# Mixer C of a bidirectional encoder: the 16-column tail chunk joined to the chunk before it in two-bank PSUM tiles

## The chip, the cores and the metric

The kernel runs on one Trainium2 chip, as the same program on all 8 cores. Each core computes one sequence of the prompt batch and one eighth of the sample sequence, with a few columns of overlap, and the cores do not talk to each other. The metric is the time on the device in microseconds (us) of the slowest core. A profile shows one execution on the slowest core; its engines are PE (TensorE matmul), PEld (TensorE weight load), DVE (VectorE), ACT (ScalarE), POOL (GpSimd) and SP (SyncE, which issues transfers here).

## What is computed

Two layers, each a mixer and a gated feed-forward block, with RMS normalisation ahead of each and residual adds. The first mixer is spatial gating plus a Fourier transform; the second is mixer C, which the change is about (D_C = 1024):

```python
def dwconv3(x, w, b):
    xp = jnp.pad(x, ((0, 0), (1, 1), (0, 0)))
    return xp[:, :-2] * w[0] + xp[:, 1:-1] * w[1] + xp[:, 2:] * w[2] + b

def mixer_c(h, w_in, conv_w, conv_b, w_out):
    p = h @ w_in
    gate_b = p[..., :D_C]
    gate_c = p[..., D_C:2 * D_C]
    z = p[..., 2 * D_C:]
    y = gate_b * dwconv3(gate_c * z, conv_w, conv_b)
    return y @ w_out

def conv_ffn(h, w_up, conv_w, conv_b, w_down):
    hu = dwconv3(h @ w_up, conv_w, conv_b)
    g, val = hu[..., :D_FF], hu[..., D_FF:]
    return (jax.nn.silu(g) * val) @ w_down
```

## The kernel before

The program goes through two passes (slabs "s" and "p"), each with 2054 columns (tokens with their overlap) and the channels on the 128 partitions. Within a pass it runs the front part, the feed-forward block `ffn(0)`, `mixer_c`, `ffn(1)` and the output.

The order of the work on each engine is the order in which the Python code emits it. A small scheduler (`Sched`) notes for each operation which named things it reads and writes, among them the eight PSUM banks as `("ps", 0)` to `("ps", 7)`, each 512 float32 columns wide. From these it puts waits on semaphores ahead of the operation. One operation may consist of many instructions: all of its waits stand ahead of its first instruction, and what it signals comes with its last one.

`mixer_c` works on eight weight tiles (the loop over `j`), each of 3072 columns: the weights of 128 channels for b, c and z. `wtile` hands out the tile and emits the load of the next one and its cast to bf16 (L283, on ACT), two buffers in turn. For each weight tile the columns are taken in chunks:

```python
CT = [(510 * n, 512, 510) for n in range(4)] + [(2040, 16, 14)]
...
bb_, bc, bz = (0, 1, 2)[n_ % 3], (3, 4)[n_ % 2], (5, 6, 7)[n_ % 3]
```

A chunk (h0, hn, nout) reads hn columns of the normalised input and gives nout. There are four chunks of 512 columns and a tail of 16, since the convolution takes one column on either side. `n_` is a running number from `uid()`, which `ffn` draws from too, four times in each of its 22 calls of `up_pair`. It picks the banks of b, c and z.

One operation on TensorE holds the 24 matmuls of a chunk: eight for c (L897), eight for z (L900), eight for b (L903). Then come six steps: L908 on ACT copies c to SBUF; L910 on DVE multiplies it by z, read from PSUM; L913 on ACT makes the middle tap of the convolution with the bias; L916 and L919 on DVE add the two outer taps; L922 on DVE multiplies by b, read from PSUM, and writes to BIG. The SBUF buffers of these steps (TMP, MM_, CC) come in two, by `n_ % 2`.

After the eight weight tiles `linear_to_X` makes the output projection from BIG (matmuls at L804, residual add at L808). Its banks come from `nb()`, a counter that goes through all eight banks in turn and that `mixer_c` does not touch between its norm and its projection. That counter stands at bank 3 when the projection of the first pass begins, and at bank 7 in the second.

`ffn` has chunks too, in `up_pair`: three of 512 columns and one of 526, whose first 512 columns and last 14 lie in two neighbouring banks (`nb2()`). L832 is its matmul into the first bank, L835 the one into the second; L843 (ACT), L847 and L851 (DVE) are its convolution.

Of the kernel before, what the change touches and what calls it, by code (L numbers as in the profile page):

```python
# [10 lines left out]
ALU = mybir.AluOpType  # L11
# [13 lines left out]
CT = [(510 * n, 512, 510) for n in range(4)] + [(2040, 16, 14)]  # L25
# [125 lines left out]
def blk(name, c, lo, hi):  # L151
    return [(name, c, b) for b in range(lo // 512, (hi - 1) // 512 + 1)]


def blks(name, cs, lo, hi):
    r = []
    for c in cs:
        r += blk(name, c, lo, hi)
    return r


def build_program():
    nc = bass.Bass("TRN2", target_bir_lowering=False)
    S = Sched()
# [40 lines left out]
    PS = nc.alloc_psum_tensor("PS", [128, 8 * 512], F32)  # L205
# [17 lines left out]
    H = HR[:, :].rearrange("p (c n) -> p c n", c=8)  # L223
    BIG = BR[:, :].rearrange("p (c n) -> p c n", c=8)

    def bank(b, n=512):
        return PS[:, b * 512:b * 512 + n]
# [17 lines left out]
    def uid():  # L245
        cnt["k"] += 1
        return cnt["k"]
# [38 lines left out]
    def wtile(pieces, ncols):  # L286
        k = wstate["i"]
        wstate["i"] += 1
        assert wplan[k][1] == ncols and len(wplan[k][0]) == len(pieces), (k, wplan[k][1], ncols)
        while wstate["issued"] <= min(k + 1, len(wplan) - 1):  # L290
            _issue(wstate["issued"])
            wstate["issued"] += 1
        return WBF[k % 2], ("wbf", k % 2)
# [18 lines left out]
    def mixc_srcs(j):  # L312
        return [w_in_c[:, kk * 1024 + j * 128:kk * 1024 + (j + 1) * 128].rearrange("(c p) o -> p c o", p=128)
                for kk in range(3)]
# [469 lines left out]
    def norm_to_H(gi):  # L784
        S.op("pool", lambda e: e.memset(H[:, :, 0:1], 0.0), [], blks("H", range(8), 0, 1))  # L785
        S.op("pool", lambda e: e.memset(H[:, :, 2055:2056], 0.0), [], blks("H", range(8), 2055, 2056))
        for (t0, tn) in TT:
            RSp, rtok = rms_tile(t0, tn)
            for c in range(8):
                S.op("dve", lambda e, c=c, t0=t0, tn=tn, RSp=RSp: e.scalar_tensor_tensor(  # L790
                    out=H[:, c, 1 + t0:1 + t0 + tn], in0=X[:, c, t0:t0 + tn],
                    scalar=gvec[:, gi * 8 + c:gi * 8 + c + 1], in1=RSp[:, 0:tn], op0=ALU.mult, op1=ALU.mult),
                    blk("X", c, t0, t0 + tn) + [rtok, "gvec"], blk("H", c, 1 + t0, 1 + t0 + tn))

    def linear_to_X(wsrc_fn, nk, rhs_fn, rhs_toks_fn, tiles=None):
        for o in range(8):
            wb, tok = wtile([wsrc_fn(o)], nk * 128)
            for (t0, tn) in (tiles or TT):
                b = nb()

                def mm(e, wb=wb, t0=t0, tn=tn, b=b):
                    ins = None
                    for k in range(nk):
                        ins = e.matmul(bank(b, tn), lhsT=wb[:, k * 128:(k + 1) * 128], rhs=rhs_fn(k, t0, tn),  # L804
                                       start=(k == 0), stop=(k == nk - 1))
                    return ins
                S.op("pe", mm, [tok] + rhs_toks_fn(t0, tn), [("ps", b)])
                S.op("dve", lambda e, o=o, t0=t0, tn=tn, b=b: e.tensor_tensor(  # L808
                    out=X[:, o, t0:t0 + tn], in0=bank(b, tn), in1=X[:, o, t0:t0 + tn], op=ALU.add),
                    [("ps", b)] + blk("X", o, t0, t0 + tn), blk("X", o, t0, t0 + tn))  # L810
# [72 lines left out]
    MM_, TMP, CC = CG, CV, SG  # L883

    def mixer_c():
        norm_to_H(0)
        cw = ccw[:, :].rearrange("p (a b) -> p a b", a=3)
        for j in range(8):
            wb, tok = wtile(mixc_srcs(j), 3072)
            for (h0, hn, nout) in CT:  # L890
                n_ = uid()
                bb_, bc, bz = (0, 1, 2)[n_ % 3], (3, 4)[n_ % 2], (5, 6, 7)[n_ % 3]

                def mm(e, wb=wb, h0=h0, hn=hn, nout=nout, bb_=bb_, bc=bc, bz=bz):
                    ins = None
                    for c in range(8):
                        e.matmul(bank(bc, hn), lhsT=wb[:, 1024 + c * 128:1024 + (c + 1) * 128],  # L897
                                 rhs=H[:, c, h0:h0 + hn], start=(c == 0), stop=(c == 7))
                    for c in range(8):
                        e.matmul(bank(bz, hn), lhsT=wb[:, 2048 + c * 128:2048 + (c + 1) * 128],  # L900
                                 rhs=H[:, c, h0:h0 + hn], start=(c == 0), stop=(c == 7))
                    for c in range(8):
                        ins = e.matmul(bank(bb_, nout), lhsT=wb[:, c * 128:(c + 1) * 128],  # L903
                                       rhs=H[:, c, h0 + 1:h0 + 1 + nout], start=(c == 0), stop=(c == 7))
                    return ins
                S.op("pe", mm, [tok] + blks("H", range(8), h0, h0 + hn), [("ps", bb_), ("ps", bc), ("ps", bz)])
                sl = n_ % 2
                S.op("act", lambda e, sl=sl, hn=hn, bc=bc: e.copy(out=TMP[sl][:, 0:hn], in_=bank(bc, hn)),  # L908
                     [("ps", bc)], [("cv", sl)])
                S.op("dve", lambda e, sl=sl, hn=hn, bz=bz: e.tensor_tensor(  # L910
                    out=MM_[sl][:, 0:hn], in0=bank(bz, hn), in1=TMP[sl][:, 0:hn], op=ALU.mult),
                    [("ps", bz), ("cv", sl)], [("cg", sl)])
                S.op("act", lambda e, sl=sl, nout=nout, j=j: e.activation(  # L913
                    out=CC[sl][:, 0:nout], in_=MM_[sl][:, 1:1 + nout], func=AF.Identity,
                    bias=ccb[:, j:j + 1], scale=cw[:, 1, j:j + 1]), [("cg", sl), "ccw", "ccb"], [("sg", sl)])
                S.op("dve", lambda e, sl=sl, nout=nout, j=j: e.scalar_tensor_tensor(  # L916
                    out=CC[sl][:, 0:nout], in0=MM_[sl][:, 0:nout], scalar=cw[:, 0, j:j + 1],
                    in1=CC[sl][:, 0:nout], op0=ALU.mult, op1=ALU.add), [("cg", sl), ("sg", sl), "ccw"], [("sg", sl)])
                S.op("dve", lambda e, sl=sl, nout=nout, j=j: e.scalar_tensor_tensor(  # L919
                    out=CC[sl][:, 0:nout], in0=MM_[sl][:, 2:2 + nout], scalar=cw[:, 2, j:j + 1],  # L920
                    in1=CC[sl][:, 0:nout], op0=ALU.mult, op1=ALU.add), [("cg", sl), ("sg", sl), "ccw"], [("sg", sl)])
                S.op("dve", lambda e, sl=sl, nout=nout, j=j, h0=h0, bb_=bb_: e.tensor_tensor(  # L922
                    out=BIG[:, j, h0:h0 + nout], in0=bank(bb_, nout), in1=CC[sl][:, 0:nout], op=ALU.mult),
                    [("ps", bb_), ("sg", sl)], blk("BIG", j, h0, h0 + nout))
        for tiles, mfn in ((TT[:2], mask_left), (TT[2:], mask_right)):
            linear_to_X(lambda o: w_out_c[:, o * 128:(o + 1) * 128].rearrange("(k p) o -> p k o", p=128),
                        8, lambda k, t0, tn: BIG[:, k, t0:t0 + tn],
                        lambda t0, tn: blks("BIG", range(8), t0, t0 + tn), tiles=tiles)
            mfn()
# [48 lines left out]
    for slab in ("s", "p"):  # L978
        S.barrier()
        S.dma("sp", lambda e, slab=slab: e.dma_start(out=maskt[:, :], in_=maskd[slab].rearrange("p c m -> p (c m)")),  # L980
              [], ["mask"], ("c", "mask"))
        f_pass(slab, 128 if slab == "s" else 16)
        S.barrier()
        dft(slab)
        S.barrier()
        front(slab)
        S.barrier()
        for tiles, mfn in ((TT[:2], mask_left), (TT[2:], mask_right)):
            linear_to_X(lambda o: w_out_ab[:, o * 128:(o + 1) * 128].rearrange("(k p) o -> p k o", p=128),
                        8, lambda k, t0, tn: BIG[:, k, t0:t0 + tn],  # L990
                        lambda t0, tn: blks("BIG", range(8), t0, t0 + tn), tiles=tiles)
            mfn()
        ffn(0)
        mixer_c()
        ffn(1)
        final_out(slab)
# [108 lines left out]
```

How the kernel before makes its waits and increments, by code:

```python
            def body(eng):  # L114
                waited = {}
                for o in ops[ename]:
                    need = {}
                    for d in o.deps:
                        if d.kind == "c":
                            if d.eng == "pe" and ename == "pe":
                                continue
                            sem, val = sems[d.eng], d.sigval
                        else:
                            sem, val = dsem[d.key], d.dval
                        if waited.get(id(sem), 0) >= val:
                            continue
                        if need.get(id(sem), (None, 0))[1] < val:
                            need[id(sem)] = (sem, val)
                    for sid, (sem, val) in need.items():
                        eng.wait_ge(sem, val)
                        waited[sid] = val
                    ins = o.fn(eng)
                    if o.kind == "c":
                        if o.sig:
                            ins.then_inc(sems[ename], 1)
                    else:
                        ins.then_inc(dsem[o.key], 16)
                if ename == "sp":
                    for sem, val in fin:
                        eng.wait_ge(sem, val)
```

## Time and profile before

| what | value |
|---|---|
| median of two runs | 4203.93 us (4176.72 to 4231.14) |
| the profiled execution, its own time | 4180.35 us |
| its span, slowest of 8 cores | 4178.8 us (the cores: 4141.8 to 4178.8) |
| PE, PEld, DVE, ACT, POOL busy | 85%, 43%, 61%, 52%, 14% |
| mean granted TensorE clock, slowest core | 0.914 |

The profile has several views. The page gives busy shares and the chain of work that ended last, followed back from the last instruction. The waits tell who waited for whom. The timeline lists instructions in order of time; of a group in one line it gives the start of the first, the length from there to the end of the last, and in square brackets the idle time of the engine before it and what ended that. The windows give the busy time of each engine in a stretch, and the granted clock of TensorE in it as a share of the full 2.4 GHz. Matmuls are pipelined, so a matmul's shown length is longer than its distance from the next.

### The profile page before, as it was taken

To read this page: it belongs to the slowest core of one execution; us is meant where nothing else is said; L and a number is where in the kernel's file an instruction comes from. 1 tells how busy PE (TensorE), PEld (TensorE's weight loads), DVE (VectorE), ACT (ScalarE), POOL (GpSimd) and SP (SyncE) were. 2 spreads that over 40 slices of the span, in tenths; PEclk is the share of its full clock that TensorE was granted. 3 is DMA by queue.
4 is the path that set the end of the run, shared out by engine and by line. 5 is a ranking of instruction groups with operands and counts; after the bars stand their busy time and mean duration, and the time that the engine had idled before them with its cause. 6 is when DMAs were issued, how large, how long until landed. Compare 5 with 4: busy or idle time off the path is not lost.

```text
span 4178.8 us, 63469 instructions; the slowest of 8 cores (4141.8 to 4178.8 us)
## 1 busy us (share of the span) xinstructions
PE 3566.2 (85%) x20184; PEld 1797.1 (43%) x20184; DVE 2529.1 (61%) x4359; ACT 2160.7 (52%) x3040; POOL 592.2 (14%) x532
## 2 busy tenths in 40 slices
PE   3888688677999979989998586779999799899996
PEld 1344577443444434434443333434444344344443
DVE  3677464455776755476776512647677655587775
ACT  4788464755554443364454514736445433465444
POOL 3222000000222100022221000002222100032220
PEclk9999776788999979989999798889999899899998
DMA  5777411222222232312222433131222321312223
GB/s 146 221 231 225 138 61 34 96 66 82 61 73 79 75 98 56 102 51 81 68 70 76 175 138 116 52 106 55 78 81 69 93 61 47 100 54 77 80 66 116
DMA packets 465110, 392.05 MB, mean 94 GB/s; under 512 B 14352, under 2 KB 430608, under 8 KB 462992
## 3 DMA queue, kind: packets, MB, share of 16 engines
q1 hardware_dynamic: 454032, 354.43, 29.4%
q0 software_dynamic: 10752, 33.56, 2.1%
q8 instruction: 169, 2.77, 0.3%
q14 instruction: 157, 1.29, 0.1%
HBM read 354.39 MB, written 33.55 MB: 93 GB/s over the span
## 4 chain that ended last, share of the span: by engine, by line
PE 71%; DMA 9%; ACT 8%; DVE 6%; issue 4%; POOL 1%; SPq 0%; DVEq 0%; ACTq 0%; POOLq 0%
PE PS L832 29%; PE PS L804 19%; DMA SCR<-xa_s 4%; PE PS L897 3%; PE PS L774 3%; PE PS L630 3%; PE PS L900 3%; PE PS L903 3%; ACT SCR L767 2%; PE PS L686 2%; DVE SCR L401 2%; ACT SCR L388 2%; PE PS L709 2%; PE PS L710 1%; PE PS L524 1%
## 5 line engine op out<-in xcount | busy, mean ns | idle before, releaser
L832 PE MATMUL PS<-HR,WBF 128*128 128x512 bf16 x5632 | 1263.8, 379 | 2.3 <-DVE SCR L851 2.3
L804 PE MATMUL PS<-BR,WBF 128*128 128x512 bf16 (+1 forms) x4800 | 869.0, 339 | 20.2 <-ACT WBF L283 4.6
L832 PEld LDWEIGHTS PS<-HR,WBF 128*128 128x128 bf16 x5632 | 542.4, 97 | 667.4 <-issue 14.2
L283 ACT CAST WBF<-WST 128x2048 bf16<-128x2048 f32 (+4 forms) x338 | 421.0, 1247 | 667.7 <-PE PS L804 527.5
L858 POOL TENSOR_TENSOR BR<-SCR 128x510 bf16<-128x510 f32 x352 | 449.5, 1277 | 1702.8 <-DVE SCR L851 1199.4
L808 DVE TENSOR_TENSOR XR<-PS,XR 128x512 f32<-128x512 f32 (+1 forms) x800 | 448.8, 584 | 370.1 <-PE PS L804 360.8
L847 DVE SCALAR_TENSOR_TENSOR SCR<-PS,fcw_s,SCR 128x510 f32<-128x510 f32 x704 | 526.7, 748 | 199.0 <-ACT SCR L843 183.4
L804 PEld LDWEIGHTS PS<-BR,WBF 128*128 128x128 bf16 x4800 | 402.0, 98 | 488.4 <-issue 40.9
L851 DVE SCALAR_TENSOR_TENSOR SCR<-PS,fcw_s,SCR 128x510 f32<-128x510 f32 x704 | 529.8, 753 | 75.4 <-DVE SCR L847 2.7
L843 ACT ACTIVATE SCR<-PS,fcb_s,fcw_s 128x510 f32<-128x510 f32 x704 | 506.6, 769 | 46.8 <-PE PS L832 32.4
L855 ACT ACTIVATE SCR<-SCR 128x510 f32<-128x510 f32 x352 | 222.4, 632 | 412.4 <-DVE SCR L851 412.3
L434 PE MATMUL PS<-HR,SCR 128*128 128x512 bf16 x1152 | 279.7, 387 | 0.4 <-ACT SCR L419 0.4
L774 PE MATMUL PS<-SCR,onesb 128*128 128x512 bf16 (+1 forms) x304 | 112.2, 538 | 195.8 <-ACT SCR L767 139.0
L835 PE MATMUL PS<-HR,WBF 128*128 128x14 bf16 x1408 | 242.6, 172 | 0.0
L415 PE MATMUL PS<-identb_s,SCR 128*128 128x128 bf16 x1152 | 90.1, 223 | 163.0 <-DVE stat L398 92.0
L790 DVE SCALAR_TENSOR_TENSOR HR<-XR,gvec_s,SCR 128x512 bf16<-128x512 f32 (+1 forms) x240 | 136.0, 644 | 124.4 <-ACT SCR L780 114.4
L401 DVE SCALAR_TENSOR_TENSOR SCR<-SCR,stat 128x1024 bf16<-128x1024 f32 x144 | 185.0, 1285 | 19.9 <-DVE stat L398 12.0
L785 POOL MEMSET HR<- 128x8 bf16 x6 | 0.8, 136 | 1347.3 <-DVE stat L382 860.0
L388 ACT ACTIVATE SCR<-SCR 128x1024 bf16<-128x1024 f32 x144 | 152.2, 1057 | 49.6 <-DMA SCR<-xa_s 41.8
L415 PEld LDWEIGHTS PS<-identb_s,SCR 128*128 128x128 bf16 x1152 | 69.4, 99 | 227.8 <-issue 227.4
L434 PEld LDWEIGHTS PS<-HR,SCR 128*128 128x128 bf16 x1152 | 108.6, 99 | 108.2 <-issue 9.4
L419 ACT COPY SCR<-PS 128x1024 bf16<-128x1024 bf16 x144 | 144.2, 1002 | 19.4 <-PE PS L415 18.3
(107 smaller groups left out, 3798.9 us busy)
## 6 DMA issues: line engine op xcount, KB each, us to landing
WST<-w_up SPq DMA_DIRECT2D x176, 512.0 KB, 5.3
SCR<-xa_s SPq DMA_DIRECT2D x128, 512.0 KB, 5.0
WST<-w_down SPq DMA_DIRECT2D x96, 320.0 KB, 3.1
WST<-w_down SPq DMA_DIRECT2D x64, 384.0 KB, 3.2
WST<-w_in_c SPq DMA_DIRECT2D x48, 512.0 KB, 5.7
F_s<-SCR POOLq DMA_DIRECT2D x128, 128.0 KB, 4.4
SCR<-F_s SPq DMA_DIRECT2D x4, 4096.0 KB, 15.6
WST<-w_out_ab SPq DMA_DIRECT2D x32, 512.0 KB, 4.1
```

Source lines behind the costliest of these rows:

```text
L283: S.op("act", lambda e, s=s, n=ncols: e.copy(out=WBF[s][:, 0:n], in_=WST[s][:, 0:n]), [("wst", s, pi) for pi in range(3)], [("wbf", s)] + ...
L401: S.op("dve", lambda e, sl=sl: e.scalar_tensor_tensor(out=XN[sl], in0=XT[sl], scalar=stat[:, 3 * sl + 2:3 * sl + 3], in1=g0bc, op0=ALU.mul ...
L434: ins = e.matmul(bank(b), lhsT=FP_HT[sl][:, c * 128:(c + 1) * 128], rhs=WIN[:, c, 0:512], start=(c == 0), stop=(c == 7))
L774: ins = e.matmul(bank(b, tn), lhsT=onesb[:, :], rhs=SQ[:, c, 0:tn], start=(c == 0), stop=(c == 7))
L804: ins = e.matmul(bank(b, tn), lhsT=wb[:, k * 128:(k + 1) * 128], rhs=rhs_fn(k, t0, tn), start=(k == 0), stop=(k == nk - 1))
L808: S.op("dve", lambda e, o=o, t0=t0, tn=tn, b=b: e.tensor_tensor(out=X[:, o, t0:t0 + tn], in0=bank(b, tn), in1=X[:, o, t0:t0 + tn], op=ALU. ...
L832: ins = e.matmul(bank(bb_, min(hn, 512)), lhsT=lt, rhs=H[:, c, h0:h0 + min(hn, 512)], start=(c == 0), stop=(c == 7))
L835: ins = e.matmul(bank(bb_ + 1, hn - 512), lhsT=lt, rhs=H[:, c, h0 + 512:h0 + hn], start=(c == 0), stop=(c == 7))
L843: S.op("act", lambda e, bb=bb, dst=dst, j=j, nout=nout: e.activation(out=dst[:, 0:nout], in_=PS[:, bb * 512 + 1:bb * 512 + 1 + nout], func ...
L847: S.op("dve", lambda e, bb=bb, dst=dst, j=j, nout=nout: e.scalar_tensor_tensor(out=dst[:, 0:nout], in0=PS[:, bb * 512:bb * 512 + nout], sc ...
L851: S.op("dve", lambda e, bb=bb, dst=dst, j=j, nout=nout: e.scalar_tensor_tensor(out=dst[:, 0:nout], in0=PS[:, bb * 512 + 2:bb * 512 + 2 + n ...
L858: S.op("pool", lambda e, sl=sl, nout=nout, slot=slot, h0=h0: e.tensor_tensor(out=BIG[:, slot, h0:h0 + nout], in0=SG[sl][:, 0:nout], in1=CV ...
```

## The change

The last two chunks of `mixer_c`, (1530, 512, 510) and (2040, 16, 14), become one of 526 columns that gives 524. For it the banks are fixed: b in 0 and 1, c in 3 and 4, z in 5 and 6; the first 512 columns (of b, c, z each) go to the first bank and the rest to the second. Behind each matmul of 512 columns stands one of 14 (for b, 12) columns with the same weights. The steps on ACT and DVE read across both banks and are emitted once. The running number `n_` is drawn four times in each weight tile, not five. The other three chunks keep their banks by `n_`.

```diff
-            for (h0, hn, nout) in CT:
+            for (h0, hn, nout) in CT[:3] + [(1530, 526, 524)]:
                 n_ = uid()
-                bb_, bc, bz = (0, 1, 2)[n_ % 3], (3, 4)[n_ % 2], (5, 6, 7)[n_ % 3]
+                merged = hn > 512
+                if merged:
+                    bb_, bc, bz = 0, 3, 5
+                else:
+                    bb_, bc, bz = (0, 1, 2)[n_ % 3], (3, 4)[n_ % 2], (5, 6, 7)[n_ % 3]
+                pall = (lambda bk: [("ps", bk), ("ps", bk + 1)]) if merged else (lambda bk: [("ps", bk)])
...
+                    for (bk, wo, sh, n_tot) in ((bc, 1024, 0, hn), (bz, 2048, 0, hn), (bb_, 0, 1, nout)):
+                        n1 = min(n_tot, 512)
+                        for c in range(8):
+                            lt = wb[:, wo + c * 128:wo + (c + 1) * 128]
+                            ins = e.matmul(bank(bk, n1), lhsT=lt, rhs=H[:, c, h0 + sh:h0 + sh + n1],
+                                           start=(c == 0), stop=(c == 7))
+                            if n_tot > 512:
+                                ins = e.matmul(bank(bk + 1, n_tot - 512), lhsT=lt,
+                                               rhs=H[:, c, h0 + sh + 512:h0 + sh + n_tot],
+                                               start=(c == 0), stop=(c == 7))
                     return ins
-                S.op("pe", mm, [tok] + blks("H", range(8), h0, h0 + hn), [("ps", bb_), ("ps", bc), ("ps", bz)])
+                S.op("pe", mm, [tok] + blks("H", range(8), h0, h0 + hn), pall(bb_) + pall(bc) + pall(bz))
...
-                S.op("act", lambda e, sl=sl, hn=hn, bc=bc: e.copy(out=TMP[sl][:, 0:hn], in_=bank(bc, hn)),
-                     [("ps", bc)], [("cv", sl)])
+                S.op("act", lambda e, sl=sl, hn=hn, bc=bc: e.copy(out=TMP[sl][:, 0:hn], in_=PS[:, bc * 512:bc * 512 + hn]),
+                     pall(bc), [("cv", sl)])
...
-                    [("ps", bb_), ("sg", sl)], blk("BIG", j, h0, h0 + nout))
+                    pall(bb_) + [("sg", sl)], blk("BIG", j, h0, h0 + nout))
```

L910 and L922 read `PS` across the two banks in the same way as L908.

## Rows read from the trace of the kernel before

**Rows 1.** The page: busy time of each engine; the chain that ended last, by engine.
```profile
PE 3566.2 (85%) x20184; PEld 1797.1 (43%) x20184; DVE 2529.1 (61%) x4359; ACT 2160.7 (52%) x3040; POOL 592.2 (14%) x532
...
PE 71%; DMA 9%; ACT 8%; DVE 6%; issue 4%; POOL 1%; SPq 0%; DVEq 0%; ACTq 0%; POOLq 0%
```

**Rows 2.** Waits of PE: line waited for, us in total, times, longest us.
```profile
PE PS L897 <- ACT SCR L908: 4.6, 14, 0.4
...
PE PS L832 <- DVE SCR L851: 2.3, 2, 1.9
```

**Rows 3.** Timeline of mixer C, one full chunk (start us, length us, engine, line).
```profile
1540.37 0.81 PE L903 MATMUL PS<-HR,WBF 128*128 128x510 bf16 x3
...
1541.02 1.89 PE L897 MATMUL PS<-HR,WBF 128*128 128x512 bf16 x8
1541.32 0.59 ACT L908 COPY SCR<-PS 128x512 f32<-128x512 f32 x1 [2.88 <-PE PS L903]
1542.08 0.69 DVE L910 TENSOR_TENSOR SCR<-PS,SCR 128x512 f32<-128x512 f32 x1 [1.14 <-ACT SCR L908]
...
1542.74 1.89 PE L900 MATMUL PS<-HR,WBF 128*128 128x512 bf16 x8
1542.87 0.81 ACT L913 ACTIVATE SCR<-SCR,ccb_s,ccw_s 128x510 f32<-128x510 f32 x1 [0.96 <-DVE SCR L910]
1543.78 0.75 DVE L916 SCALAR_TENSOR_TENSOR SCR<-SCR,ccw_s 128x510 f32<-128x510 f32 x1 [1.01 <-ACT SCR L913]
...
1544.64 0.75 DVE L919 SCALAR_TENSOR_TENSOR SCR<-SCR,ccw_s 128x510 f32<-128x510 f32 x1
1545.49 0.69 DVE L922 TENSOR_TENSOR BR<-PS,SCR 128x510 bf16<-128x510 f32 x1
```

**Rows 4.** Timeline of mixer C around a tiny chunk, first pass.
```profile
1549.65 1.89 PE L903 MATMUL PS<-HR,WBF 128*128 128x510 bf16 x8
...
1551.38 0.35 PE L897 MATMUL PS<-HR,WBF 128*128 128x16 bf16 x8
...
1551.63 0.59 ACT L908 COPY SCR<-PS 128x512 f32<-128x512 f32 x1 [2.82 <-PE PS L903]
...
1552.47 1.89 PE L897 MATMUL PS<-HR,WBF 128*128 128x512 bf16 x8 [0.35 <-ACT SCR L908]
```

**Rows 5.** Timeline of PE, a two-bank chunk of the feed-forward block, narrow matmuls.
```profile
1856.96 0.17 PE L835 MATMUL PS<-HR,WBF 128*128 128x14 bf16 x1
...
1860.62 0.17 PE L835 MATMUL PS<-HR,WBF 128*128 128x14 bf16 x1
```

**Rows 6.** Groups by line and shape, DVE: count, busy us, mean ns, idle before.
```profile
L851 DVE SCALAR_TENSOR_TENSOR SCR<-PS,fcw_s,SCR 128x510 f32<-128x510 f32 x528 | 395.5, 749 | 57.0 <-DVE SCR L847 2.7
...
L851 DVE SCALAR_TENSOR_TENSOR SCR<-PS,fcw_s,SCR 128x524 f32<-128x524 f32 x176 | 134.3, 763 | 18.3
```

**Rows 7.** Windows: stretch and length, busy by engine, PEclk, DMA share, GB/s.
```profile
1527.90:1533.50 5.60, 5.58 (x14) 2.03 (x15) 5.50 (x15) 2.91 (x2) 0.00 (x0) 0.50 0.22 64
...
1540.00:1703.00 163.00, 160.73 (x890) 74.58 (x889) 90.99 (x149) 61.19 (x81) 0.13 (x1) 1.00 0.18 49
...
1707.60:1711.00 3.40, 3.40 (x10) 1.16 (x9) 2.42 (x7) 1.33 (x2) 0.00 (x0) 0.50 0.00 0
...
3356.60:3359.60 3.00, 3.00 (x15) 1.20 (x16) 3.00 (x5) 2.48 (x3) 0.00 (x0) 0.50 0.02 5
...
3537.10:3540.50 3.40, 3.40 (x9) 1.22 (x8) 1.14 (x4) 0.95 (x2) 0.00 (x0) 0.50 0.35 103
```

**Rows 8.** Timeline: last tiny chunk and first projection matmul, first and second pass.
```profile
1703.93 0.35 PE L897 MATMUL PS<-HR,WBF 128*128 128x16 bf16 x8
...
1706.67 13.50 PE L804 MATMUL PS<-BR,WBF 128*128 128x512 bf16 x54 [1.99 <-ACT SCR L908]
...
3531.50 0.35 PE L897 MATMUL PS<-HR,WBF 128*128 128x16 bf16 x8
...
3536.69 8.54 PE L804 MATMUL PS<-BR,WBF 128*128 128x512 bf16 x31 [4.44 <-DVE SCR L910]
```

More of the change, by code:

```diff
@@ L889, in mixer_c, with mm @@
             wb, tok = wtile(mixc_srcs(j), 3072)
-            for (h0, hn, nout) in CT:
+            for (h0, hn, nout) in CT[:3] + [(1530, 526, 524)]:
                 n_ = uid()
-                bb_, bc, bz = (0, 1, 2)[n_ % 3], (3, 4)[n_ % 2], (5, 6, 7)[n_ % 3]
-                def mm(e, wb=wb, h0=h0, hn=hn, nout=nout, bb_=bb_, bc=bc, bz=bz):
-                    ins = None
[L896 to L904, printed above, removed]
+                merged = hn > 512
[4 more added lines that the diff above has]
+                pall = (lambda bk: [("ps", bk), ("ps", bk + 1)]) if merged else (lambda bk: [("ps", bk)])
+                def mm(e, wb=wb, h0=h0, hn=hn, nout=nout, bb_=bb_, bc=bc, bz=bz, merged=merged):
+                    ins = None
+                    for (bk, wo, sh, n_tot) in ((bc, 1024, 0, hn), (bz, 2048, 0, hn), (bb_, 0, 1, nout)):
[8 more added lines that the diff above has]
+                                               start=(c == 0), stop=(c == 7))
@@ L910, in mixer_c @@
                 S.op("dve", lambda e, sl=sl, hn=hn, bz=bz: e.tensor_tensor(
-                    out=MM_[sl][:, 0:hn], in0=bank(bz, hn), in1=TMP[sl][:, 0:hn], op=ALU.mult),
-                    [("ps", bz), ("cv", sl)], [("cg", sl)])
+                    out=MM_[sl][:, 0:hn], in0=PS[:, bz * 512:bz * 512 + hn], in1=TMP[sl][:, 0:hn], op=ALU.mult),
+                    pall(bz) + [("cv", sl)], [("cg", sl)])
                 S.op("act", lambda e, sl=sl, nout=nout, j=j: e.activation(
@@ L922, in mixer_c @@
                 S.op("dve", lambda e, sl=sl, nout=nout, j=j, h0=h0, bb_=bb_: e.tensor_tensor(
-                    out=BIG[:, j, h0:h0 + nout], in0=bank(bb_, nout), in1=CC[sl][:, 0:nout], op=ALU.mult),
-                    [("ps", bb_), ("sg", sl)], blk("BIG", j, h0, h0 + nout))
+                    out=BIG[:, j, h0:h0 + nout], in0=PS[:, bb_ * 512:bb_ * 512 + nout], in1=CC[sl][:, 0:nout],
+                    op=ALU.mult),
+                    pall(bb_) + [("sg", sl)], blk("BIG", j, h0, h0 + nout))
         for tiles, mfn in ((TT[:2], mask_left), (TT[2:], mask_right)):
```

## Prediction

> **What bounds the kernel now.** I read the page from the top: busy shares, then the chain that ended last [rows 1]. TensorE is busy for 85% of the span and carries 71% of that chain, so time that TensorE loses is lost to the kernel, and time that ACT or DVE saves is not gained unless TensorE was waiting for it. The waits of TensorE come next [rows 2]: inside mixer C it waits 4.6 us in all, 14 times, at most 0.4 us, always for the ACT copy of L908. The feed-forward block, whose last chunk already is a two-bank tile, waits 2.3 us in all for its DVE work. So both stages run at the pace of the matmuls before the change.
>
> Then the timeline of mixer C. One full chunk [rows 3] is 24 matmuls at a pace of 0.215 us (8 of L897 from 1541.02, the next eight from 1542.74), 5.18 us in all. Behind it stands a chain of six steps on two engines: copy of the c gate (L908, ACT), times z (L910, DVE), middle tap (L913, ACT), two outer taps (L916 and L919, DVE), times the b gate (L922, DVE). The last matmul ends at 1540.37 + 0.81 = 1541.18, L922 ends at 1545.49 + 0.69 = 1546.18: the chain takes **5.00 us**, nearly as long as TensorE needs for the next chunk. It is hidden today because the next chunk writes three other banks: with n the chunk's number, b lies in bank n mod 3, c in 3 + n mod 2, z in 5 + n mod 3. Before a chunk starts, L908 of two chunks ago and L910 and L922 of three chunks ago have to be over.
>
> **What the change removes.** Per weight tile one tiny chunk goes, 16 in the program. On ACT and DVE its six small steps vanish, but neither engine sets the pace, so that is worth nothing by itself. On TensorE the tiny chunk runs from 1551.38 to the start of the next chunk at 1552.47, 1.09 us, 0.35 of it waiting [rows 4]. The 384 narrow matmuls stay, each now behind a wide one with the same weights. That pairing already runs in the feed-forward block [rows 5]: from the first narrow one at 1856.96 to the sixteenth at 1860.62 are 15 pairs, 0.244 us a pair against 0.215, so the narrow one adds 0.029, and 24 add 0.70 us. Gain: 1.09 - 0.70 = 0.39 us at each of 14 places inside the mixers (seven in each; the two ends come below), **5.5 us**.
>
> **What the change adds.** The merged chunk always takes banks 0 and 1, 3 and 4, 5 and 6, and its matmuls are one operation, with every wait ahead of the first matmul. Now the neighbours. The chunk before it has c in bank 3 or 4, so the merged chunk always waits for that chunk's L908. If its number mod 3 is 0 or 1, its b lies in bank 0 or 1 too, and the merged chunk waits for L922, the whole chain. The same holds for the first chunk of the next weight tile behind the merged one. What is queued behind the waiting matmul is everything on TensorE; nobody else can use the time.
>
> Counting the numbers: every up_pair draws four from the same counter, so n starts at 1 + 88 = 89 in the first pass, and at 89 + 32 + 88 + 88 = 297 in the second. The merged chunks are 92, 96, ... 120 and 300, 304, ... 328. Among the 15 boundaries of a pass (eight into a merged chunk, seven out of one) ten meet a neighbour with number mod 3 of 0 or 1, and five meet the residue 2. Both passes: **20 full stalls, 10 short ones**.
>
> Price of a full stall: the chain of 5.00 us, then TensorE's wake-up. A chunk released by L908 started at 1552.47, and that L908 ended at 1551.63 + 0.59 = 1552.22, so 0.25 us [rows 4]. Unhindered, the next chunk starts 0.16 us before the last one's end (1541.02 against 1541.18). In all 5.00 + 0.25 + 0.16 = 5.41 us, times 20: **108.2 us**. Price of a short stall: the chunk ended at 1549.65 + 1.89 = 1551.54 and L908 was over at 1552.22, so 0.68 + 0.25 + 0.16 = 1.09 us, times 10: **10.9 us**. Ten of the full stalls wait for the chain of a merged chunk, whose steps are 14 to 16 columns wider and read across two banks; in the feed-forward block the same widening costs a DVE step 763 - 749 = 14 ns [rows 6], six steps 0.08 us: **0.8 us**.
>
> The two ends of the mixers [rows 8]. In the first pass the tiny chunk's start and the output projection's are 2.74 us apart (1703.93, 1706.67); after, 0.70 for the narrow matmuls and, since the projection's first bank is 3, a short stall: 1.79. In the second they are 5.19 apart (3531.50, 3536.69), waiting for L910 in bank 7; after, bank 7 is free, one projection tile (8 x 0.215 = 1.72) runs, and the next, in bank 0, waits out the rest of the 5.41: 0.70 + 3.69 = 4.39. Together **1.8 us** gained.
>
> Not on the path: the weight cast of 3072 columns stands in ACT's queue behind L913 of the merged chunk and ahead of the next chunk's L908, so it delays no chain that TensorE waits for, and the loads behind it get more time, not less. If that cover were gone, a late cast would hold the next weight tile's first chunk.
>
> Stalls alone: 108.2 + 10.9 + 0.8 - 5.5 - 1.8 = **112.6 us**.
>
> **The clock.** From 1540 to 1703 the granted clock is 1.00, although that window holds short waits of 0.35 us [rows 7, 4]. Around longer idle times it falls to 0.50, the lower of its two levels (1.2 GHz): after the idle 1.99 us ahead of the projection in one pass a stretch of 3.4 us at 0.50, after the 4.44 us in the other again 3.4 [rows 7, 8], and at the two starts of the mixer, behind the gappy norm, 5.6 and 3.0. At half clock half of the stretch is lost: 15.4 / 2 / 4 = 1.93 us a time on average. A full stall idles TensorE 5.25 us, longer than either idle time that was followed by the lower clock, so I charge each with 1.93: 20 x 1.93 = **38.6 us**. Bounds: nothing, or half of the longest stretch, 2.8 each (56 us).
>
> A short stall idles 0.93 us. No row shows what that does; the nearest are the 0.35 us that leave the clock alone and the 1.99 us that do not. I take nothing, and keep 10 x 1.93 = 19.3 us for the range. The Trainium skill ("TensorE: Matmul & The Clock Gate", section on psum-queue depth-cycling) reports of a kernel that cycled through PSUM banks that even micro-idles between groups of matmuls made the clock swing. By that rule the short stalls pay as well and the sum is 112.6 + 38.6 + 19.3 = 170.5 instead of 151.2. In this trace the 0.35 us waits do not bear it out, the 1.99 us do.
>
> Sum: 112.6 + 38.6 = 151.2 us. Against the profiled execution's own 4180.35 us (span 4178.8): **4332 us**, +3.6%. The median of the two runs shown, 4203.93, lies 24 us above the profiled execution; a time after that stood as high would be 4355.
>
> **Rivals.**
> *A, the other side: the banks are free in time.* Two-bank tiles cost the feed-forward block almost no wait (2.3 us [rows 2]). If the wait of the merged chunk were over before its turn, only the gains stay: -5.5 - 1.8, 4173 us. It decides only if neither neighbour shares a bank with the merged chunk, as with tiles that move on through all eight banks; the fixed numbers 0, 3, 5 speak against it.
> *B, stalls without clock loss.* 4180.35 + 112.6 = 4293. For it: nothing but that the steady part is at 1.00; against it: both idle times in rows 8 were followed by 0.50.
> *C, TensorE waits for L908 alone.* All 30 boundaries short: 30 x 1.09 - 7.3 = +25.4, 4206. It needs the b and z banks not to collide, which two residues of three contradict.
> *D, every stall drops the clock*, short ones too: 4180.35 + 170.5 = 4351; with 2.8 for each of 30, 4180.35 + 112.6 + 84 = 4377.
>
> **Chances.** Forecast 72% (with its clock bounds 4293 to 4349, own range 4310 to 4350), D 9%, B 10%, C 5%, A 4%. The range leaves A and C out, takes in B and D's upper end: 4280 to 4380. A measurement of this kernel can tell about 2% from no change, that is 4120 to 4288 around the median shown: no case lies below, A and C lie inside, B just above. Slower 0.91, same 0.08, faster 0.01.
>
> **What the profile would show.** Waits of TensorE in mixer C: L897-line matmuls idle some 105 us for L922 (20 times, at most 5.4 us) and some 9 us for L908 (10 times); the granted clock of the mixer's stretch well under 1.00; each mixer stage about 75 us longer, all other stages unchanged; narrow matmuls spaced 0.03 us behind wide ones. I am wrong if the waits number other than 20 and 10, if a full one is not near 5.25 us, or if the clock stays at 1.00 through them.

## The result, and the profile after

The changed kernel is **slower**: the ratio to the kernel before is 1.0401, with a 95% interval of 1.0359 to 1.0442. The median of eleven runs is 4338.92 us, that of ten runs of the kernel before 4176.05. The forecast was 4332, with a range of 4280 to 4380.

In some executions the cores of one die run at a lower granted clock: the ratios leave such runs out, the medians do not, and all rows below are from core 7, which ran undisturbed in every profile shown and is also the core of the rows before. Its span went from 4178.8 to 4317.7 us, 138.9 more; the stages that the change does not touch together took 26.9 us less in this execution, so the stage that it does touch tells more. These windows hold mixer C of the first and the second pass, from its first matmul to the first matmul of the output projection; first before, then after (columns as in [rows 7]: window and length, busy us by engine with instructions in brackets for PE, PEld, DVE, ACT, POOL, then granted clock, DMA share, GB/s):

```profile
1527.90:1706.70 178.80, 174.52 (x961) 80.62 (x962) 100.11 (x169) 66.95 (x88) 0.27 (x2) 0.98 0.20 54
3356.80:3536.70 179.90, 173.14 (x966) 80.28 (x964) 102.79 (x173) 67.26 (x89) 0.27 (x2) 0.99 0.20 53
```

```profile
1505.00:1766.30 261.30, 202.90 (x960) 86.29 (x960) 95.00 (x140) 63.68 (x72) 0.27 (x2) 0.86 0.14 37
3408.90:3672.10 263.20, 200.74 (x961) 85.74 (x962) 97.99 (x143) 65.58 (x74) 0.27 (x2) 0.86 0.14 37
```

Together 358.7 us before and 524.5 after: 165.8 more, and that is the whole loss (4% of 4176 is 167). DVE and ACT do a little less work than before, as the diff says, and it helps nobody. TensorE is busy longer with the same matmuls, and the clock in these stretches is 0.86.

The waits of TensorE after, against [rows 2] (line waited for, us in total, times, longest us). The lines have other numbers in this kernel: the matmuls of the mixer are L905 and, the narrow ones, L908; then come L914, the copy of c; L916, the product with z; L919, L922 and L925, the taps; and L928, the product with b. L804 is the output projection:

```profile
PE PS L905 <- DVE BR L928: 68.7, 13, 5.7
...
PE PS L905 <- ACT WBF L283: 37.0, 7, 5.6
...
PE PS L905 <- ACT SCR L914: 9.0, 10, 1.2
...
PE PS L804 <- DVE BR L928: 5.2, 1, 5.2
...
PE PS L804 <- ACT SCR L914: 0.9, 1, 0.9
```

There are 13 + 7 long waits and 10 short ones inside the mixers. The seven that are put down to L283, a weight cast, are waits for the chain as well: in each of the 20 TensorE starts 0.14 to 0.35 us behind the end of L928. The timeline behind the first merged chunk shows one of the seven, against [rows 3] (start, length, engine, line):

```profile
1536.80 0.17 PE L908 MATMUL PS<-HR,WBF 128*128 128x12 bf16 x1
1537.06 0.60 ACT L914 COPY SCR<-PS 128x526 f32<-128x526 f32 x1 [11.39 <-PE PS L908]
1537.77 0.70 DVE L916 TENSOR_TENSOR SCR<-PS,SCR 128x526 f32<-128x526 f32 x1 [9.52 <-ACT SCR L914]
1538.57 0.82 ACT L919 ACTIVATE SCR<-SCR,ccb_s,ccw_s 128x524 f32<-128x524 f32 x1 [0.90 <-DVE SCR L916]
1539.30 2.73 ACT L283 CAST WBF<-WST 128x3072 bf16<-128x3072 f32 x1
1539.56 0.77 DVE L922 SCALAR_TENSOR_TENSOR SCR<-SCR,ccw_s 128x524 f32<-128x524 f32 x1 [1.09 <-ACT SCR L919]
1540.43 0.77 DVE L925 SCALAR_TENSOR_TENSOR SCR<-SCR,ccw_s 128x524 f32<-128x524 f32 x1
1541.30 0.70 DVE L928 TENSOR_TENSOR BR<-PS,SCR 128x524 bf16<-128x524 f32 x1
...
1542.15 8.05 PE L905 MATMUL PS<-HR,WBF 128*128 128x512 bf16 x24 [5.17 <-ACT WBF L283]
```

L928 ends at 1542.00, the cast at 1542.03, and TensorE starts at 1542.15. The cast is that of the weight tile after next, on which these matmuls do not depend; TensorE waits on ACT's counter for the copy L914, long past, and the cast is merely the last thing counted there. The same timeline has the clock: 24 matmuls take 8.05 us here, against 5.18 us for a chunk in the prediction.

### The profile page after: what moved, and what is told of

Same layout as the page of the kernel before. It is cut to its first block, busy times and chain, and to the rows that moved or that the text cites. A ratio compares the mean times of both kernels' runs of the same rounds, so it can differ in the third digit from the quotient of the medians.

```text
span 4409.6 us, 63153 instructions; the slowest of 8 cores (4308.0 to 4409.6 us)
## 1 busy us (share of the span) xinstructions
PE 3700.1 (84%) x20184; PEld 1827.9 (41%) x20184; DVE 2531.7 (57%) x4295; ACT 2159.5 (49%) x3008; POOL 591.9 (13%) x532
## 4 chain that ended last, share of the span: by engine, by line
PE 70%; ACT 9%; DMA 9%; DVE 7%; issue 4%; DVEq 0%; SPq 0%; ACTq 0%; POOL 0%; POOLq 0%
PE PS L832 28%; PE PS L804 18%; PE PS L905 9%; DMA SCR<-xa_s 4%; PE PS L630 3%; PE PS L774 2%; ACT SCR L767 2%; ACT SCR L388 2%; PE PS L709 1%; PE PS L686 1%; PE PS L710 1%; DVE SCR L401 1%; PE PS L524 1%; DMA WST<-w_in_ab 1%; ACT WBF L283 1%
## 5 line engine op out<-in xcount | busy, mean ns | idle before, releaser
L832 PE MATMUL PS<-HR,WBF 128*128 128x512 bf16 x5632 | 1316.0, 390 | 0.8 <-DVE SCR L851 0.8
L804 PE MATMUL PS<-BR,WBF 128*128 128x512 bf16 (+1 forms) x4800 | 899.8, 347 | 22.5 <-ACT WBF L283 5.8
L832 PEld LDWEIGHTS PS<-HR,WBF 128*128 128x128 bf16 x5632 | 555.3, 100 | 704.3 <-issue 180.2
L283 ACT CAST WBF<-WST 128x2048 bf16<-128x2048 f32 (+4 forms) x338 | 421.0, 1247 | 701.2 <-PE PS L804 562.2
L804 PEld LDWEIGHTS PS<-BR,WBF 128*128 128x128 bf16 x4800 | 409.8, 99 | 514.2 <-issue 148.8
L905 PE MATMUL PS<-HR,WBF 128*128 128x512 bf16 (+1 forms) x1536 | 403.2, 418 | 115.9 <-DVE BR L928 68.6
L905 PEld LDWEIGHTS PS<-HR,WBF 128*128 128x128 bf16 x1536 | 161.8, 106 | 346.9 <-issue 202.4
L914 ACT COPY SCR<-PS 128x512 f32<-128x512 f32 x64 | 37.6, 588 | 333.9 <-PE PS L905 192.6
L916 DVE TENSOR_TENSOR SCR<-PS,SCR 128x512 f32<-128x512 f32 x64 | 44.5, 695 | 250.9 <-ACT SCR L914 250.9
```

Of the source, the lines that this page charges most:

```text
L283: S.op("act", lambda e, s=s, n=ncols: e.copy(out=WBF[s][:, 0:n], in_=WST[s][:, 0:n]), [("wst", s, pi) for pi in range(3)], [("wbf", s)] + ...
L832: ins = e.matmul(bank(bb_, min(hn, 512)), lhsT=lt, rhs=H[:, c, h0:h0 + min(hn, 512)], start=(c == 0), stop=(c == 7))
L905: ins = e.matmul(bank(bk, n1), lhsT=lt, rhs=H[:, c, h0 + sh:h0 + sh + n1], start=(c == 0), stop=(c == 7))
```

## Experiments

The theory had two terms: waits for shared banks (112.6 us) and a clock that falls at each long wait. The first experiment takes away the second term alone. Added lines move the line numbers again: where L937 or L930 stands below, it is the product with b.

### Filling the long waits

```diff
+                i_ = (0, 510, 1020, 1530).index(h0)
+                if (merged and (n_ - 1) % 3 < 2) or (i_ == 0 and j > 0 and n_ % 3 < 2):
+                    def fill(e, wb=wb):
+                        ins = None
+                        for c in range(24):
+                            ins = e.matmul(bank(2), lhsT=wb[:, c * 128:(c + 1) * 128], rhs=H[:, c % 8, 0:512],
+                                           start=(c == 0), stop=(c == 23))
+                        return ins
+                    S.op("pe", fill, [tok] + blks("H", range(8), 0, 512), [("ps", 2)])
                 S.op("pe", mm, [tok] + blks("H", range(8), h0, h0 + hn), pall(bb_) + pall(bc) + pall(bz))
```

> The kernel after, with 24 extra matmuls of 512 columns into bank 2, which nobody reads, ahead of each of the 20 boundaries where the chunk waits for the neighbour's whole chain. They take 24 x 0.215 = 5.16 us, less than the wait of 5.25, so the waits stay as long and only the idle time of TensorE is filled. Theory (20 full stalls cost 112.6 us together with the short ones and the gains, and beside that each lets TensorE's clock fall and so loses another 2.8 us): the granted clock in mixer C stays at 1.00 apart from its first microseconds, and the time is about 4176 + 113 = 4289 us, some 50 below the kernel after. Rival 1 (the clock costs nothing by itself; what lies beyond 113 us comes from longer chains or from the two-bank matmuls): the time stays at 4339, or goes up by what the filling overshoots. Rival 2 (the filling runs into the waits): over 4350.

Measured: ratio 1.0288 (1.0246 to 1.0330), median 4295.79 us. Mixer C, both passes:

```profile
1515.20:1749.60 234.40, 227.90 (x1201) 102.93 (x1202) 95.13 (x139) 63.85 (x72) 0.27 (x2) 0.99 0.15 41
3385.00:3624.00 239.00, 228.34 (x1200) 102.83 (x1201) 98.27 (x143) 65.61 (x74) 0.27 (x2) 0.99 0.15 41
```

473.4 us, 114.7 more than before, against 112.6 forecast for the waits; the clock is back at 0.99. TensorE does 480 matmuls more than the kernel after and the stage is 51 us *shorter*. So the loss does come in two parts, 114.7 for the waits and 51.1 for the clock (524.5 - 473.4), and both rivals fall. The filling does not shorten or lengthen the waits: from the start of the last matmul of a chunk ahead of one of the 20 boundaries to the start of the first of the chunk behind it are 5.56 us on average in the kernel after and 5.55 in this one. It also says that the 20 waits are all the long waits there are inside the mixers: the fills were put by the count of n, and no long wait is left beside them (1.3 us for the b product, in three places).

### The same merged chunk with neighbours in free banks

```diff
-                    bb_, bc, bz = (0, 1, 2)[n_ % 3], (3, 4)[n_ % 2], (5, 6, 7)[n_ % 3]
+                    bb_, bc, bz = (0 if h0 == 510 else 2), (3, 4)[n_ % 2], (5 if h0 == 510 else 7)
```

> The kernel after, with other banks for the chunks of 512 columns: the first and the third of each weight tile take b in bank 2 and z in bank 7, which the merged chunk leaves free, the second takes b in 0 and z in 5. The merged chunk and its two-bank matmuls are unchanged. Theory (the loss is the wait for shared b and z banks): all 30 boundaries become short ones, which wait for the copy of c alone: 30 x 1.09 = 33 us, less 7 us of gains, and no fall of the clock at idle times of 0.93 us: 4176 + 25 = about 4201 us, and no wait of TensorE for L928 inside the mixer. Rival (the two-bank form itself is slow, by its matmuls or by reads across two banks): stays near 4339. Rival (short idle times lower the clock as well): 30 x 1.9 more, about 4258.

It was timed twice; the first time gave 4214.38 us, without an interval.

> The kernel after with the neighbours' b and z in the banks that the merged chunk leaves free, once more, since its first timing had one usable run. Its stage lengths there (192.5 and 194.6 us for mixer C on core 7 against 178.8 and 179.9 before) say 28 us more than before: about 4200 us, 0.7% slower than before, where the kernel after is 4.0% slower.

Measured the second time: ratio 1.0063 (1.0043 to 1.0083), median 4199.32 us. The waits of TensorE in the mixers, and the two stages (second timing):

```profile
PE PS L905 <- ACT SCR L914: 26.7, 30, 1.0
```

```profile
1494.20:1685.10 190.90, 176.46 (x961) 79.13 (x962) 94.92 (x139) 63.78 (x72) 0.27 (x2) 0.99 0.19 50
3318.80:3512.70 193.90, 174.88 (x967) 78.72 (x964) 98.68 (x144) 66.00 (x75) 0.27 (x2) 1.00 0.19 50
```

All 30 boundaries are short, 0.89 us each, and the mixers take 384.8 us, 26.1 more than before (25.4 forecast). The matmuls, the two-bank reads and the running numbers are those of the kernel after; only bank numbers differ, and 3.4 of the 4.0% are gone. The two-bank form is not slow. Rival C's 4206 us is about what this kernel takes: it was the price of another choice of banks, not of the change as made. And 30 short idle times leave the clock at 0.99 or more, against rival D.

### One wait for six banks, or three waits

```diff
...
-                S.op("pe", mm, [tok] + blks("H", range(8), h0, h0 + hn), pall(bb_) + pall(bc) + pall(bz))
+                for part in ((bc, 1024, 0, hn), (bz, 2048, 0, hn), (bb_, 0, 1, nout)):
+                    S.op("pe", lambda e, part=part, mm=mm: mm(e, [part]), [tok] + blks("H", range(8), h0, h0 + hn),
+                         pall(part[0]))
```

`mm` takes the list of its parts as an argument here. The order of the matmuls and the banks are those of the kernel after.

> The kernel after, with the banks as they are, but the matmuls of a chunk as three operations (c, z, b) in place of one, each with its own waits ahead of it and its own signal behind it; the order of the matmuls is the same. Theory (the price comes from one wait for all six banks ahead of the first matmul): the copy of c may start 3.4 us before the chunk's end, the products 1.7 us before it, so the chain ends about 2.5 us after the chunk, and the next chunk needs its b banks only 3.9 us after it starts. No wait over 0.1 us is left, the clock stays up: 4176 less the 7 us of gains, less the two waits ahead of the output projection and the clock stretches behind them (some 7 us): about 4162 us. Rival (banks collide in any case, in whatever order the waits stand): stays well above 4200.

Measured: ratio 0.9989 (0.9955 to 1.0022), the fastest runs at 4153.70 and 4154.28 us. TensorE has no wait left inside the mixers; ahead of the projection there is one of 2.5 us:

```profile
PE PS L804 <- DVE BR L930: 2.5, 1, 2.5
```

```profile
1510.60:1683.20 172.60, 172.60 (x965) 80.10 (x963) 96.53 (x141) 65.00 (x74) 0.13 (x1) 0.99 0.21 56
3323.20:3498.40 175.20, 172.67 (x967) 80.14 (x965) 98.67 (x144) 66.06 (x75) 0.27 (x2) 0.99 0.20 55
```

347.8 us, 176.7 less than the kernel after with the same banks. The collisions of banks are still there; what made them cost 5.3 us was that c had to wait for the bank of b, which it does not write, and that the copy of c had to wait for the matmuls of z and b, which it does not read. The split takes away both at once, and no run tells them apart. With three operations the same timeline has the steps of a merged chunk while TensorE goes on (54 matmuls follow without a gap; L921 is the middle tap):

```profile
1532.52 0.82 ACT L921 ACTIVATE SCR<-SCR,ccb_s,ccw_s 128x524 f32<-128x524 f32 x1 [2.18 <-DVE SCR L918]
...
1533.35 11.82 PE L905 MATMUL PS<-HR,WBF 128*128 128x512 bf16 x54
...
1535.25 0.70 DVE L930 TENSOR_TENSOR BR<-PS,SCR 128x524 bf16<-128x524 f32 x1 [0.17 <-PE PS L905]
```

### Three waits without joining the tail

```diff
...
-                S.op("pe", mm, [tok] + blks("H", range(8), h0, h0 + hn), [("ps", bb_), ("ps", bc), ("ps", bz)])
+                for part in ((bc, 1024, 0, hn), (bz, 2048, 0, hn), (bb_, 0, 1, nout)):
+                    S.op("pe", lambda e, part=part, mm=mm: mm(e, *part), [tok] + blks("H", range(8), h0, h0 + hn),
+                         [("ps", part[0])])
```

> The kernel before (tiny chunk and rotating banks), with the matmuls of a chunk as the same three operations (c, z, b). Theory (joining the tail saves TensorE only its waits around the tiny chunk, since the 384 narrow matmuls stay and cost 0.70 us a weight tile behind wide ones against 0.74 alone): the 4.6 us of waits in the mixer and the two waits ahead of the projection go, about 4162 us, the same as the joined kernel in three operations within 3 us. Rival (joining is worth something by itself, on ACT and DVE): this one is slower than the joined kernel in three operations by 5 us or more.

Measured: ratio 0.9959 (0.9938 to 0.9981), fastest runs 4152.94 and 4153.89 us. Mixer C:

```profile
1515.80:1688.30 172.50, 172.49 (x968) 79.90 (x965) 100.45 (x170) 67.32 (x89) 0.13 (x1) 0.99 0.21 56
3329.80:3504.20 174.40, 172.24 (x966) 79.78 (x964) 102.22 (x173) 67.39 (x89) 0.27 (x2) 0.99 0.20 55
```

346.9 us, where the joined kernel in three operations takes 347.8. Once no engine waits, joining the tail is worth nothing: DVE does 202.7 us of work in these stages without joining and 195.2 with it, and the stage is no shorter for it. So the rival falls. This version takes 0.4% less time than the kernel before, from which it differs by the split into three operations alone.

### How long an idle time the clock stands

The clock's term was forecast at 38.6 us and came to 51. Filling the long waits only in part leaves a shorter idle time at the end of each.

```diff
-                        for c in range(24):
+                        for c in range(12):
```

(and the last index of `stop` accordingly; with 6 in the second kernel).

> The kernel after with 12 extra matmuls (2.6 us) in place of 24 ahead of each full stall, in bank 2, read by nobody: the wait ends at the same time, and TensorE idles the last 2.7 us of it. It tells what the length of an idle time does to the clock. The waits cost 113 us in any case. Theory (the lower clock lasts longer behind a longer idle time: 3.4 us behind the 1.99 and the 4.44 of the kernel before, 6.8 behind the 5.2 of the kernel after): one stretch of 3.4 each, 1.7 us lost, mixer C together 359 + 113 + 34 = 506 us, the program about 4323. Rival (every fall costs the same 2.8): mixer C 528, the program about 4345. Rival (2.7 us is too short for a fall): mixer C 473 as in the filled kernel, the program about 4290.

Measured with 12: ratio 1.0336 (1.0245 to 1.0426). The waits are down to 2.65 us ((39.3 + 13.8) / 20):

```profile
PE PS L905 <- DVE BR L937: 39.3, 15, 3.0
...
PE PS L905 <- ACT WBF L283: 13.8, 5, 3.1
```

```profile
1526.70:1533.00 6.30, 6.30 (x51) 3.17 (x50) 0.00 (x0) 0.32 (x1) 0.00 (x0) 1.00 0.00 0
1538.80:1542.00 3.20, 3.20 (x9) 1.03 (x7) 0.00 (x0) 0.00 (x0) 0.00 (x0) 0.50 1.03 289
1504.00:1744.50 240.50, 207.92 (x1081) 92.57 (x1081) 95.12 (x139) 63.79 (x72) 0.27 (x2) 0.96 0.15 40
3386.90:3630.00 243.10, 207.40 (x1081) 92.27 (x1082) 98.09 (x143) 65.59 (x74) 0.27 (x2) 0.96 0.15 40
```

The first two lines are stretches behind the first and the second stall: the one ran at 1.00 throughout, behind the other the clock was at 0.50. In the trace's record of the granted clock 7 of the 20 stalls are followed by a fall, of 3.4 us each, which begins 0.7 to 1.4 us after TensorE has started again. Mixer C takes 483.6 us, 10.2 more than fully filled. None of the three expectations holds; what was expected to be one answer for all stalls is a share of them.

The 6 matmuls were run twice. The first time gave 4323.02 us, without an interval; the rows are of the second.

> The same with 6 extra matmuls (1.3 us): TensorE idles the last 4.0 us of each full stall. Theory (length of the idle time sets the length of the lower clock): between the two, near the 4.44 us of the kernel before, one stretch of 3.4: mixer C about 506 us, the program about 4323. Rival (every fall costs the same 2.8): mixer C 528 us, as in the kernel after without filling.

> The kernel with 6 extra matmuls ahead of each full stall once more, since the first profile was disturbed: TensorE idles the last 4.0 us of each full stall. With 12 extra matmuls (2.7 us of idle) the clock fell at 7 of 20 stalls, for 3.4 us each, and mixer C took 483.5 us; with none (5.2 us of idle) it fell at 20 of 20, for 6.8, and mixer C took 524.5. Theory (the longer the idle time, the likelier and the longer the fall): a fall at nearly all 20, of 3.4 for most: mixer C 473 + 20 x 1.7 = about 507 us. Rival (only the number of falls changes, each costs 2.8): 528.

Measured the second time: 4324.88 and 4329.86 us, without an interval.

```profile
1530.90:1537.70 6.80, 5.53 (x25) 2.25 (x26) 1.02 (x2) 0.00 (x0) 0.00 (x0) 0.50 0.00 0
1508.90:1766.60 257.70, 212.64 (x1020) 90.94 (x1021) 95.11 (x139) 63.72 (x72) 0.27 (x2) 0.87 0.14 37
3399.70:3658.70 259.00, 209.73 (x1021) 90.18 (x1022) 97.86 (x143) 65.35 (x73) 0.27 (x2) 0.89 0.14 38
```

Mixer C takes 516.7 us, 43.3 more than fully filled: 19 of 20 stalls with a fall, 14 of them of 6.8 us and five of 3.4. I had expected mostly the short kind, 507 us; the rival's 528 is no better.

## Why the prediction was right, and which term was off

**The waits.** Inside the mixers their number, kind and length came out as counted. From the rows after: 20 long waits of together 68.7 + 37.0 = 105.7 us (5.29 each; forecast 20 x 5.25 = 105), ten short ones of 9.0 (forecast 9.3). The fully filled kernel puts the whole term at 114.7 us, against 112.6. The price of a chain read from [rows 3] and of TensorE's wake-up from [rows 4] carried over, since the chain does not change when TensorE idles beside it.

One end of the mixers came out otherwise. The output projection of the second pass waits 5.17 us ahead of its first matmul, for L928 of the last merged chunk (the L804 row above): a 21st long wait. The prediction, and the section on the kernel, put `nb()` at bank 7 there and so expected a first tile that is free to run. But L928 of a merged chunk reads banks 0 and 1 only, so the first tile needs one of these; counting the calls of `nb()` in the code gives bank 1. In the kernel before, the last full chunk had its b in bank 1, and its L922, not the L910 that the profile names, ended the wait of 4.44 us up to 3536.69:

```profile
3535.86 0.69 DVE L922 TENSOR_TENSOR BR<-PS,SCR 128x510 bf16<-128x510 f32 x1
3536.46 0.17 DVE L910 TENSOR_TENSOR SCR<-PS,SCR 128x16 f32<-128x16 f32 x1
```

L922 ends 0.14 us ahead of that start and L910 0.06, and no long wait of the kernel after ends less than 0.14 us behind its L928. So this end loses some 0.8 us (an estimate: 0.70 + 0.16 + 5.17 against 5.19) where the prediction gains 0.8. These 1.6 us are most of the difference between 112.6 and 114.7.

**The gains.** No run measures the 5.5 us by themselves. The nearest comparison is between the two kernels in three operations, 347.8 us with joining and 346.9 without: where TensorE does not wait, joining gains nothing, since the narrow matmuls stay.

**Two-bank reads.** The three steps that read across two banks take 0.60, 0.70 and 0.70 us in the timeline above (L914, L916, L928), against 0.59, 0.69 and 0.69 in [rows 3]; an outer tap, which reads SBUF, takes 0.77 against 0.75. That is the small widening that [rows 6] had.

**The clock.** This is the term that was mis-sized: forecast 38.6, measured 51.1 us, 2.56 a stall where 1.93 was taken. The step that failed is the average over the four stretches of [rows 7], all of core 7. Two of them, at the mixer's starts, are the ends of falls that had begun some 8 us earlier, and one stood behind an idle time of only 1.99 us. The fourth, of 3.4 us behind the wait of 4.44, was the exception among the cores: on the seven others of the same execution the fall around that wait is of 6.8 us. Core 1 shows it (the clock is the third number from the end):

```profile
3504.30:3511.10 6.80, 4.96 (x12) 1.80 (x13) 2.90 (x8) 1.33 (x2) 0.00 (x0) 0.50 0.26 77
```

Around an idle time of 5.3 us in the kernel after the stretch is mostly of 6.8 too:

```profile
1527.20:1534.00 6.80, 5.61 (x25) 2.27 (x26) 0.94 (x2) 0.00 (x0) 0.00 (x0) 0.50 0.00 0
1534.00:1536.90 2.90, 2.90 (x24) 1.36 (x22) 0.00 (x0) 0.00 (x0) 0.00 (x0) 1.00 0.00 0
1540.90:1547.60 6.70, 5.45 (x13) 1.90 (x14) 1.00 (x2) 1.13 (x1) 0.00 (x0) 0.50 0.68 183
1547.70:1560.00 12.30, 12.30 (x59) 5.51 (x58) 5.36 (x8) 2.80 (x4) 0.00 (x0) 1.00 0.10 26
```

TensorE works for 5.61 and 5.45 us of the two stretches at 0.50 and loses half of that, 2.8 and 2.7: the upper bound that the prediction had kept, from the longest stretch of [rows 7]. That bound gives 56 us, a little over the 51.1 measured. The range took it in.

**The rivals.** A (banks free in time) does not happen with these banks in one operation; it takes the split. Tiles that move on through all eight banks were not tried. B is the filled kernel, 4295.79 us against 4293. C is near the kernel with free banks, 4199.32 against 4206. D's 4351 is 4.1% above its baseline, so by the number alone D fits the measured 4.0% better than the forecast does. That is a coincidence: 30 waits of 0.89 us leave the clock at 0.99 or more, and what the forecast lacks belongs to the long waits. So the part of the rule of the Trainium skill (TensorE: Matmul & The Clock Gate, on psum-queue depth-cycling) that speaks of micro-idles is not borne out by these short waits. The cost that it tells of, of a clock that falls and rises again between bursts, is what the 5.3 us waits show: 0.50 in the stretch from 1527.20, 1.00 in the one from 1534.00.

**The baseline.** The sum was made against the profiled execution's 4180.35 us. The median before, with more runs, is 4176.05, so the 24 us by which the first median stood higher were not the kernel's.

## What to carry to other kernels

When a tile grows to more banks at fixed places, list for each boundary which banks it shares with its neighbours and who reads them last: the price is that reader's whole chain as soon as one operation carries all the waits. Giving each bank group its own wait and its own signal removed the 166 us here without moving a bank, and was worth more than the joining itself. A wait of TensorE is priced with its length and with what the clock loses around it, which for waits of 4 to 5 us was about half of the wait again. And a stretch of low clock is read on all cores before it becomes a price: here the one core that was read was the exception.

## What the hardware showed

The idle time at a stall was varied with the kernel otherwise the same; the extra matmuls ahead of it are the only other difference. The clock's fall is neither all or nothing nor proportional (20 stalls each, 30 in the first line; the last two columns are those of mixer C, both passes; core 7):

| TensorE idle at the stall, mean | stalls with a fall to 0.50 | length of the fall | mixer C, us | more than filled, us |
|---|---|---|---|---|
| 0.9 us (free banks) | none seen | | 384.8 | not comparable |
| about 0 (24 matmuls) | none seen | | 473.4 | |
| 2.65 us (12 matmuls) | 7 | 3.4 us | 483.6 | 10.2 |
| 3.96 us (6 matmuls) | 19 | 14 of 6.8, 5 of 3.4 | 516.7 | 43.3 |
| 5.29 us (none) | 20 | 19 of 6.8, 1 of 3.4 | 524.5 | 51.1 |

Between 2.65 and 3.96 us of idle time the cost rises fourfold. In the kernel after each fall begins while TensorE still waits, 0.5 to 2.8 us before it starts again. The other cores agree with core 7: with 12 matmuls, 7 or 8 of the 20 stalls have a fall on each of the eight. Length alone does not decide at 2 to 3 us: with 12 matmuls a wait of 2.36 us has a fall and one of 3.10 us has none. The wait of 2.0 to 2.2 us ahead of the first projection in the kernel before has one on all eight cores, the wait of 2.5 us ahead of the second projection in the joined kernel in three operations on two of the eight. What does decide was not tried. And matmuls whose result nobody reads made the stage 51 us shorter, only by keeping TensorE from idling.
